# Output projection by token tile, router on raw residual rows, first four experts picked separately

## The diff under test

The output projection runs tile by tile, both halves of a tile in turn, and takes both panels at its start. The rows of each finished tile are transposed raw, without norm or modulation, within the next tile's products. The router's weights are multiplied once, early, by the norm gain and the modulation's scale (`rtc`); the shift's part becomes a bias per stream (`rt_bias`), made by small products in the mixer of layer 0. The logit product uses four groups of 32 TensorE columns, one group per token tile, and the row norm is multiplied into the logits. Squares, root and row scaling run tile by tile. The pick matrices of experts 0 to 3 are made first, and the gather of these follows at once; those of the other twelve come after it, and the factors for adding back after the first gate product. Cut to its core:

```diff
+def out_steps(tiles):
+    R, last, steps = BankPlan.REL, tiles[-1], []
+    for t in tiles:
+        if t != tiles[0]:
+            steps += [("rT", t - 1, 0), ("rT", t - 1, 1)]
+        steps += [("wo", 0, t)] + [R] * (t == last) + [("wo", 1, t)] + [R] * (t == last)
+    return steps + [("rT", last, 0), ("rT", last, 1), ("lgT",)]
...
# TensorE, mixer of layer 0
+        for l in range(DEPTH):
+            for k in range(KT):
+                last = mm(bank[0:EXPERTS, 2 * l:2 * l + 2], view(router[:, l, :], KT, EXPERTS)[:, k, :],
+                          mods[l][:, 24 + k, :], start=l == 0 and k == 0, stop=l == DEPTH - 1 and k == KT - 1)
...
+        mm(bank[:, 0:64], one_col[0:EXPERTS, :].to_broadcast([EXPERTS, P]), rt_diag[:, :, :, :].rearrange("p a b c -> p (a b c)"),
+           start=True, stop=True).then_inc(pe_done, 1)
...
-        for n in range(2):
-            project("mix0", [(t, ("wo", n, t)) for t in range(4)], panel(0, HALF), qk)
+        def project_out(layer, lhs, tiles):
...
+            slots = [panel(0, HALF), panel(0, HALF)]
...
+            def route(bank, some, ks):
+                for k in ks:
...
+                    for t in some:
+                        j = t - first
+                        last = mm(bank[32 * j:32 * j + 32, 0:P], rtc[:, layer + t // 2, k, :], rT[:, k, P * t:P * t + P],
+                                  start=k == 0, stop=k == KT - 1)
+                return last
+            for t in tiles:
+                for n in range(2):
+                    if n and t == last_tile:
+                        logits = open_bank(pe, stage, ("lgT",))
+                        route(logits, tiles[:-1], range(KT))
+                    bank = open_bank(pe, stage, ("wo", n, t))
+                    for k in range(KT):
+                        if k == 4 and n == 0 and t != first:
+                            pe.wait_ge(Q["streams_ready"], base + t - first)
+                            raw_T(t - 1, 0)
+                            raw_T(t - 1, 1)
+                        a = P * (t - first)
+                        last = mm(bank, lhs[:, k, a:a + P], slots[n][:, k, :], start=k == 0, stop=k == KT - 1)
+                    last.then_inc(pe_done, 1)
+            pe.wait_ge(Q["half_ready"], base + len(tiles))
+            raw_T(last_tile, 0)
+            pe.wait_ge(Q["streams_ready"], base + len(tiles))
+            raw_T(last_tile, 1)
+            route(logits, tiles[-1:], range(4))
+            route(logits, tiles[-1:], range(4, KT)).then_inc(pe_done, 1)
...
# TensorE, expert stage
-            gate_rows_bcast(stage, src, 4 if layer == 0 else 10)
-            norm_T(stage, 2 * layer + 2, xh, tiles)
...
-            for k in range(KT):
-                last = mm(bank[0:EXPERTS, lo:2 * SEQ], rt[:, k, :], hT[:, k, lo:2 * SEQ], start=k == 0, stop=k == KT - 1)
...
+            nc.tensor.transpose(bank[:, 0:rows], logit_T[0:rows, :], ident[0:rows, 0:rows]).then_inc(pe_done, 1)
...
-            for m, s in enumerate(src):
-                bank = open_bank(pe, stage, ("idx", s))
-                pe.wait_ge(Q["block_ready"], 2 * layer + m + 1)
-                mm(bank, one_col[0:64, :].to_broadcast([64, P]), block_idx[:, s, :], start=True, stop=True).then_inc(pe_done, 1)
-            transposes(stage, ("it",), [top_idxf, top_val])
-            wait_emptied(pe, stage, ("it",))
-            bank = open_bank(pe, stage, ("rep",))
-            mm(bank[:, 0:P], rep_mat, sel_T, start=True, stop=True).then_inc(pe_done, 1)
+            gate_rows_bcast(stage, src, 4 if layer == 0 else 10)
+            bank = open_bank(pe, stage, ("idx0",))
+            pe.wait_ge(Q["block_ready"], 2 * layer + 1)
+            mm(bank[:, 0:P * len(src)], one_col[0:64, :].to_broadcast([64, P]),
+               block_0[:, src[0]:, :].rearrange("p a b -> p (a b)"), start=True, stop=True).then_inc(pe_done, 1)
...
-            pe.wait_ge(Q["pick_ready"], layer + 1)
+            wait_emptied(pe, stage, ("idx0",))
+            pe.wait_ge(Q["tile_xh"], 4 * layer + len(tiles))
             gather(stage, 0, ("x",))
+            transposes(stage, ("it",), [top_idxf, top_val])
+            pe.wait_ge(Q["block_ready"], 2 * layer + 2)
+            for s in src:
+                bank = open_bank(pe, stage, ("idx", s))
+                mm(bank[:, 0:3 * P], one_col[0:64, :].to_broadcast([64, P]), block_r[:, s, :], start=True, stop=True
+                   ).then_inc(pe_done, 1)
...
# ScalarE, per tile
+                act.wait_ge(Q["streams_ready"], at)
+                A(xh[:, t, :], tokens[t], ACT.Square, accum_out=ss[:, t:t + 1]).then_inc(Q["tile_squares"], 1)
+                act.wait_ge(Q["tile_ms"], at)
+                A(rs[:, t:t + 1], rs[:, t:t + 1], ACT.Sqrt).then_inc(Q["tile_rms"], 1)
+                if not last:
+                    tile_rows(layer, t, at)
+                    take(stage, ("rT", t, 0), rT[:, 0:4, P * t:P * t + P])
...
# VectorE, logits
-            V.tensor_copy(logit[:, lo:64], bank[:, lo:64]).then_inc(freed, 1)
+            TTo(lv, view(bank[:, 0:32 * nt], nt, 32)[:, :, 0:EXPERTS], spread(rs[:, tiles[0]:4], EXPERTS), ALU.mult
+                ).then_inc(freed, 1)
             wait_emptied(dve, stage, ("lg",))
...
+            for s in src:
+                rows = view(logit, 4, EXPERTS)[:, 2 * s:2 * s + 2, :]
+                ins = TTo(rows, rows, rt_bias[:, layer, s, :].unsqueeze(1).to_broadcast([P, 2, EXPERTS]), ALU.add)
```

More of the change, by code:

```diff
@@ L181, in plan_second @@
     mix0 += [("yT", k) for k in range(KT)]
-    for n in range(2):
-        mix0 += [("wo", n, t) for t in range(4)] + [R]
+    mix0 += out_steps(range(4))
     banks.plan("mix0", mix0)
@@ L204, in plan_second @@
     mix1 += [("yT", m) for m in range(4)]
-    for n in range(2):
-        mix1 += [("wo", n, 2), ("wo", n, 3), R]
+    mix1 += out_steps((2, 3))
     banks.plan("mix1", mix1)
@@ L227, in plan_moe @@
     gather = [("x", s, m) for m in range(2) for s in src]
-    moe = [("gbc", s, n) for s in src for n in range(2)] + [("hT", k) for k in range(KT)] + [("lgT",), ("lg",), ("afT",)]
-    moe += [("idx", s) for s in src] + [("it",), ("rep",)] + gather
+    moe = [("lg",), ("afT",)] + [("gbc", s, n) for s in src for n in range(2)] + [("idx0",)] + gather
+    moe += [("it",)] + [("idx", s) for s in src]
     banks.plan(f"moe{layer}", moe)
@@ L234, in plan_moe @@
             order += [EV, (kind, e), R]
+        elif kind == "r":
+            order += [("rep",)]
         elif kind == "x":
@@ L501, in tensor, with raw_T @@
             wait_emptied(pe, "mix0", ("yT", k))
-        for n in range(2):
-            project("mix0", [(t, ("wo", n, t)) for t in range(4)], panel(0, HALF), qk)
+        def project_out(layer, lhs, tiles):
+            stage, first, last_tile = f"mix{layer}", tiles[0], tiles[-1]
+            base = 4 * layer
+            slots = [panel(0, HALF), panel(0, HALF)]
+            def raw_T(t, m):
+                transposes(stage, ("rT", t, m), [tokens[t][:, P * k:P * k + P] for k in range(4 * m, 4 * m + 4)])
+            def route(bank, some, ks):
+                for k in ks:
+                    if k % 4 == 0:
+                        for t in some:
+                            wait_emptied(pe, stage, ("rT", t, k // 4))
+                    for t in some:
+                        j = t - first
[15 more added lines that the diff above has]
+                        last = mm(bank, lhs[:, k, a:a + P], slots[n][:, k, :], start=k == 0, stop=k == KT - 1)
+                    last.then_inc(pe_done, 1)
+            pe.wait_ge(Q["half_ready"], base + len(tiles))
[4 more added lines that the diff above has]
+            route(logits, tiles[-1:], range(4, KT)).then_inc(pe_done, 1)
@@ L505, in moe @@
+        project_out(0, qk, (0, 1, 2, 3))
         def moe(layer):
             src = streams_of(layer)
-            tiles = range(4) if layer == 0 else (2, 3)
+            tiles = (0, 1, 2, 3) if layer == 0 else (2, 3)
             stage = f"moe{layer}"
-            gate_rows_bcast(stage, src, 4 if layer == 0 else 10)
-            norm_T(stage, 2 * layer + 2, xh, tiles)
-            pe.wait_ge(Q["router_loaded"], 32)
-            rt = view(router[:, layer, :], KT, EXPERTS)
-            bank = open_bank(pe, stage, ("lgT",))
@@ L514, in moe @@
-            lo = P * tiles[0]
-            for k in range(KT):
-                last = mm(bank[0:EXPERTS, lo:2 * SEQ], rt[:, k, :], hT[:, k, lo:2 * SEQ], start=k == 0, stop=k == KT - 1)
-            last.then_inc(pe_done, 1)
-            wait_emptied(pe, stage, ("lgT",))
+            rows = 32 * len(tiles)
+            wait_emptied(pe, f"mix{layer}", ("lgT",))
             bank = open_bank(pe, stage, ("lg",))
-            for t in tiles:
-                last = nc.tensor.transpose(bank[:, 16 * t:16 * t + 16], logit_T[:, P * t:P * t + P],
-                                           ident[0:EXPERTS, 0:EXPERTS])
@@ L607, in moe @@
                     down(e)
+                elif kind == "r":
```

(142 more changed lines are left out.)

54 lines of the change are left out of this document (29 added, 25 removed).

## The program it belongs to

```python
x = x + mod_l[2] * o_lat                       # o_lat = finish(y) @ w_out
h_lat = modulate(rmsnorm(x, norm_ffn_g[i]), mod_l[3], mod_l[4])
x = x + mod_l[5] * expert_choice_ffn(h_lat, moe_router[i], moe_w_gate[i], moe_w_up[i], moe_w_down[i])
# layer 0 does the same with ctx and mod_c

def expert_choice_ffn(h, router, w_gate, w_up, w_down):   # 16 experts, cap = 32 tokens each
    aff = jax.nn.softmax(h @ router, axis=-1)
    gate, idx = lax.top_k(jnp.swapaxes(aff, 1, 2), cap)
    xs = h[bidx, idx]
    hid = silu(einsum('becd,edf->becf', xs, w_gate)) * einsum('becd,edf->becf', xs, w_up)
    y = einsum('becf,efd->becd', hid, w_down) * gate[..., None]
    return zeros_like(h).at[bidx, idx].add(y)
```

## Baseline

| | before |
|---|---|
| time, median of 3 | 2761.96 us |
| profiled execution, its own time | 2762.47 us |
| its span | 2760.5 us |
| TensorE matmul busy | 2369.9 us (86%) |
| VectorE busy | 586.8 us (21%) |
| ScalarE busy | 366.6 us (13%) |
| moved by DMA | 651.91 MB |
| granted TensorE clock, mean | 0.942 |

### Its profile

One profiled execution on the slowest core, in us unless ns is written; L12 is line 12 of the kernel. 1 busy time (PEld: TensorE's weight loads), 2 busy tenths in 40 slices (PEclk: granted clock), 3 DMA queues, 4 the chain that ended last, 5 costly groups with the idle time before them and its releaser, 6 DMA issues.

```text
span 2760.5 us, 39200 instructions
## 1 busy us (share of the span) xinstructions
PE 2369.9 (86%) x17674; PEld 1541.7 (56%) x17674; DVE 586.8 (21%) x1220; ACT 366.6 (13%) x846; POOL 30.4 (1%) x56
## 2 busy tenths in 40 slices
PE   8999999989999999899886897888799866656655
PEld 6787788477877884445544554554454533323322
DVE  1201100022011000534534121222211431101112
ACT  1211000012110000235413000000102310000000
POOL 0000000000000000000000000000000000000000
PEclk9999999999999999999998999999999978877786
DMA  8444685454347754200051999999910067999997
GB/s 296 152 132 152 234 269 200 147 189 143 132 152 242 262 216 152 102 1 1 1 213 58 426 426 426 426 427 426 376 62 0 0 244 332 427 428 427 427 427 297
DMA packets 165385, 651.91 MB, mean 236 GB/s; under 512 B 8038, under 2 KB 55522, under 8 KB 140514
## 3 DMA queue, kind: packets, MB, share of 16 engines
q1 hardware_dynamic: 161392, 639.66, 59.3%
q0 software_dynamic: 3312, 8.79, 1.0%
q10 hardware_dynamic: 514, 0.94, 0.1%
HBM read 648.27 MB, written 1.08 MB: 235 GB/s over the span
## 4 chain that ended last, share of the span: by engine, by line
PE 53%; issue 28%; DMA 14%; DVE 3%; ACT 1%; DVEq 0%; POOL 0%; SPq 0%; ACTq 0%; POOLq 0%
PE psum L1847 11%; DMA ring<-in_moe_w_up 10%; PE psum L1703 8%; PE psum L1780 6%; PE psum L423 6%; PE psum L1862 5%; PE psum L1768 3%; PE psum L570 3%; PE psum L415 2%; DMA ring<-in_moe_w_gate 2%; PE psum L1830 1%; PE psum L1681 1%; PE psum L1729 1%; DMA ring<-in_moe_w_down 1%; PE psum L493 1%
## 5 line engine op out<-in xcount | busy, mean ns | idle before, releaser
L570 PE MATMUL psum<-ring,arena 128*32 128x256 f32 x6144 | 406.0, 421 | 179.5 <-DMA ring<-in_moe_w_up 95.6
L570 PEld LDWEIGHTS psum<-ring,arena 128*32 128x32 f32 x6144 | 219.5, 119 | 362.2 <-issue 156.6
L1847 PE MATMUL psum<-ht,ring 128*128 128x256 f32 x1408 | 310.3, 382 | 2.1 <-ACT ht L1902 2.1
L1847 PEld LDWEIGHTS psum<-ht,ring 128*128 128x128 f32 x1408 | 267.2, 191 | 41.6 <-issue 5.7
L587 PE MATMUL psum<-ring,lnp 128*32 128x256 f32 x3072 | 194.3, 407 | 70.2 <-DMA ring<-in_moe_w_down 64.9
L423 PE MATMUL psum<-ring,ht 128*128 128x512 f32 x448 | 194.8, 593 | 0.0
L587 PEld LDWEIGHTS psum<-ring,lnp 128*32 128x32 f32 x3072 | 104.2, 116 | 159.3 <-issue 54.9
L1780 PE MATMUL psum<-ht,ring 128*128 128x256 f32 x768 | 166.7, 379 | 0.0
L1780 PEld LDWEIGHTS psum<-ht,ring 128*128 128x128 f32 x768 | 145.9, 190 | 20.7 <-issue 1.0
L1862 PE MATMUL psum<-ring,arena 128*128 128x512 f32 x352 | 151.5, 592 | 2.3 <-DVE arena L2122 2.3
L1273 DVE TENSOR_TENSOR arena<-psum,arena 32x512 f32<-32x512 f32 (+1 forms) x128 | 70.8, 553 | 383.9 <-PE psum L587 382.6
(11 more groups left out here) (320 smaller groups left out, 1975.3 us busy)
## 6 DMA issues: line engine op xcount, KB each, us to landing
ring<-in_moe_w_gate SPq DMA_DIRECT2D x64, 2048.0 KB
ring<-in_moe_w_up SPq DMA_DIRECT2D x64, 2048.0 KB
ring<-in_moe_w_down SPq DMA_DIRECT2D x64, 2048.0 KB
ring<-in_w_in SPq DMA_DIRECT2D x52, 1024.0 KB
ring<-in_ada_w SPq DMA_DIRECT2D x48, 1024.0 KB
ring<-in_w_ffn_gate SPq DMA_DIRECT2D x22, 1024.0 KB
ring<-in_w_ffn_up SPq DMA_DIRECT2D x22, 1024.0 KB
ring<-in_w_ffn_down SPq DMA_DIRECT2D x20, 1024.0 KB
```

Source lines behind the costliest of these rows:

```text
L570: last = mm(bank[32 * j:32 * j + 32, SPLIT * m:SPLIT * m + SPLIT], x_four[:, k, e % 4, SLOTS * m:SLOTS * m + SLOTS], slot[:, k % 4, SPLIT ...
L1847: last = mm(bank[:, SEQ * u:SEQ * u + SEQ], slot[:, k, SEQ * u + P * h:SEQ * u + P * h + P], xT[:, k, :], start=k == 0, stop=k == KT - 1)
```

## A guess before measuring

Bound by a chain of small dependent steps, and behind it transfers, where the change acts. From 2762 us, minus 19 (layer 0) and 12.5 (layer 1), plus 2 (mixer), came 2732.5 us; predicted 2733 us, range 2726 to 2742.

## Measured

Faster: a run takes 1.1% less time than it did.

| | before | after |
|---|---|---|
| time, median of 4 | 2761.72 us (2760.38 to 2764.52) | 2730.65 us (2730.30 to 2734.84) |
| span of the profiled execution | 2760.5 us | 2728.3 us |
| matmul busy / VectorE / ScalarE | 2369.9 / 586.8 / 366.6 us | 2356.9 / 583.0 / 373.3 us |
| granted clock, mean | 0.942 | 0.952 |

The ratio is 0.9889 with a 95% interval of 0.9876 to 0.9901: 31.1 us less. In the two profiled executions the span fell by 32.2 us: TensorE was busy for 13.0 us less, at a slightly higher mean clock, and without a product to run for 19.2 us less. So most of the gain, though not all of it, is waiting that went.

The account below looks back on a forecast made before the run.

Parts of the forecast that it names:

- What the end depends on: Both expert stages: transfers at 426 and 427 GB/s set the pace, so what counts is how early the first expert starts.
- The two output panels: Both w_out panels freed only in the last tile: two more panels need about 10 us, landing before the first expert.
- Layer 0, forecast 19 us net: Layer 0, projection to first expert: 51.7 us become about 27.5, gain 24, less about 5 us added inside the projection.
- From the projection's end to the logits: Layer 0: 25.9 us shrink to 4.8 us for the last half tile's residual, four transposes, eight narrow products, two evictions.
- From there to the gather: Layer 0, logits to gather: 17.0 us become about 12; top-32 search stays, only the first four experts' picks are made.
- The work put into the projection: Layer 0's projection: 24 transposes at up to 0.138 us and the routing products add about 5 us.
- gather and index products: Layer 0, before the first expert: the gather stays at 8.8 us, with about 2 us of index products behind it.
- Layer 1, forecast 12.5 us net: Layer 1, half the tiles: 37.8 us before the first expert become about 23, and its projection grows by 2 us.
- The mixer, forecast 2 us more: Mixer of layer 0: the bias products and their broadcast add about 2 us.
- The sum: Whole kernel: 2762 - 19 - 12.5 + 2 = 2732.5 us, 1.1% faster.
- The fear that did not come: Both projections at 1.2 GHz instead of 2.4: some 83 us become 166, about 2815 us; slower by over 0.2%: chance 0.03.

Follow-up runs that it names:

- the groups in turn: Changed kernel with layer 0's routing products of tiles 0 to 2 ordered tile after tile instead of one product of each tile in turn: 2734.5 us.

## Looking back

### Why the prediction was right, and which terms were off

**What the end depends on.** The forecast said that the expert stages run at the pace of the transfers, so that what counts is when the first expert starts. This held and was shown: transfers run at 426 and 427 GB/s before and after, and with 20 more small products ahead of the first gather in each layer the stretch from projection to first expert grew by 27.2 us and the time by 27.1 us. In the traces of all eight kernels measured, the time from layer 0's first expert to layer 1's projection is 709.1 to 713.2 us and from layer 1's first expert to the end 468.0 to 472.8 us, while the first expert of layer 1 itself starts anywhere from 2258.7 to 2289.6 us. The rule so holds to some 2 us per layer, not exactly. The two output panels that the new order frees only in the last tile did land in time, as forecast: from 1472 to 1477 us the transfers already stand still at 0 GB/s, and the first expert starts at 1490. The main cause of the gain is that the stretch from the start of the output projection to the first expert became shorter, from 108.6 to 87.1 us in layer 0 and from 67.7 to 56.4 us in layer 1, 32.7 us together. The Trainium skill, "DMA: Bandwidth & Descriptors", section "Measured (HBM→SBUF, 128 partitions, SWDGE, issued from GpSimd)", has 425 GB/s for a load of 16 MB. These traces agree, with 426 and 427 for panels of 2 MB issued from SyncE.

**Layer 0, forecast 19 us net.** Measured 21.4 us, from the projection's start to the first expert. (The first expert starts 18.7 us earlier, which looks like the forecast but also holds the mixer's 2.8 us, priced apart below.) From the projection's end to the logits were forecast 4.8 us, measured 4.2 (1465.1 to 1469.3), against 25.9 before. From there to the gather about 12, measured 11.8, against 17.0. The work put into the projection was forecast at 5 us: it takes 62.2 instead of 56.9 us. One term was too high: gather and index products, forecast 8.8 + 2 us, took 8.9 us together. The gather took 7.41 us at a granted clock of 1.00; in the kernel before it took 8.82 us, with 0.50 in its first 2 us. The forecast carried the old price over and did not foresee the clock, so this part of the gain is luck.

**Layer 1, forecast 12.5 us net.** Measured 11.2 us, so the gain was forecast 1.3 us too high. The projection grew by 2.8 us, not 2 (one tile's transposes 1.04, its routing products 1.94), and what follows it takes 23.8 us, not 23. In that the forecast missed a wait of 1.78 us ahead of the first expert on the pick matrices of the other twelve experts (L1343). PSUM banks are counted from zero in each stage; in layer 1 the index products are the ninth unit of theirs and so have bank 0, which the first gate product also needs. What it costs was not tried.

**The mixer, forecast 2 us more.** The projection of layer 0 starts 2.8 us later. Of that, 1.4 us are there before the last heads and come from the new bias products and their broadcast; in the rest, products that are the same in both kernels took longer (10.56 us at a granted clock of 0.86 against 8.92 us at 1.00). Why the clock was lower there stays open.

**The sum.** The terms gave 29.5 us, measured were 31.1 us. In the traces the end moved by 32.2 us: 21.4 and 11.2 us in the two stretches, less 2.8 us in the mixer, and 0.9 and 1.4 us in the two expert stages behind them, which were priced at nothing. That the sum is so near is luck in part: layer 0 gave 2.4 us more than forecast, layer 1 1.3 us and the mixer 0.8 us less.

**Which part pays.** With the norm of the last tile ahead of that tile's transposes again, all else as changed, the kernel took 2745.6 us, 14.9 us more: having the norm off the way to the router is the largest single part found. Part of it is the clock, as the eight routing products behind the longer wait took 3.59 instead of 1.94 us. With the picks of all experts before the gather again it took 2738.3 us, 7.7 us more, of which 2.2 us are a gather at a lower clock; the pick split put alone into the kernel before saved 4.5 us, between 0.3 and 8. With the old order of the projection, half by half, and all the rest, it took 2732.8 us, the same within an interval of 14 us. So the order by tile that names the change is not what pays; the likely reason, that both orders leave one tile's short chain behind the last product, was not tried by itself. The two parts that were put back make 22.6 us of the 31.1. The other 8.5 us were not tried alone: among them are the transposes of the other tiles inside the projection and the narrow product with the router.

**The fear that did not come.** The strongest way to a slower kernel was a lower clock through both projections, from the transposes and waits between tiles. Sixteen projection products between two groups of transposes took 13.90 us, 0.87 us each, as the 64 of layer 0 before do (57.07 us, 0.89 each). The granted clock was 1.00 there (1423.6 to 1437.0 us); only the first stretch of each projection had less, 0.87 and 0.90. The forecast priced both projections at 83 us, while in the kernel before they take 56.9 + 29.9 = 86.8 us; the slip touches only this case, which did not come.

### What to carry to other kernels

Where a stage runs at the pace of its transfers and its buffers are full before it starts, price a change by one interval: from a fixed point ahead of the stage to its first released buffer. Take a norm off the path by using raw data in the product and scaling the small result: here this was worth some 15 us in two layers. To have only one tile's chain stand behind the last product goes with it; what that gives alone was not measured. Before crediting a reordering, put the old order back alone: here it made no difference that could be measured.

### What the hardware showed beside this

The first gather has the same 64 records in all kernels and took from 7.41 us (changed kernel and the one with the norm first) over 8.82 (before), 9.04, 9.35 and 9.57 to 10.20 and 10.29 us, with granted clocks between 0.50 and 1.00 at its start. Each is one profiled execution. Kernels with the same instructions from the logits to the gather differ by 2.9 us there (7.41 changed, 10.29 with the groups in turn), with the same idle times of 1.58 and 0.97 us just before it, at a granted clock of 1.00 in the first and 0.70 in the second over the gather. A difference of 3 us between two such kernels can therefore be this alone; the rows of the stage tell more than the total. What sets the clock there stays open.

Products of 32 columns in three different column groups ran 4.61 / 1.95 = 2.4 times as fast when interleaved as in turn, on float32 and 128 columns, both at a granted clock of 1.00. The Trainium skill, "TensorE: Matmul & The Clock Gate", section "Why this matters for your kernels", has 2.38 times for three such tiles at 512 columns; this trace is near it.
